# Query steps placed among key steps, and eight more blocks in the weight ring

**Trace summary.** How to read it: one execution, slowest core, us unless ns; L and a number is a source line. 1 busy time by engine, 2 the same in 40 slices (tenths; PEclk the granted TensorE clock), 3 DMA queues, 4 the chain that set the end, 5 groups by cost and what they waited for, 6 DMA issues and landing times. The chain is left out here.

```text
span 838.5 us, 10767 instructions; the slowest of 8 cores (832.7 to 838.5 us)
## 1 busy us (share of the span) xinstructions
PE 780.1 (93%) x4508; PEld 461.3 (55%) x4508; DVE 339.7 (41%) x564; ACT 276.0 (33%) x396; POOL 67.1 (8%) x34
## 2 busy tenths in 40 slices
PE   8999999999999999999999999999988999877585
PEld 4788888877787887874348733332322344221121
DVE  5645265337224365577523220501036457830200
ACT  5514275237323466675432122101210300141010
POOL 0000000001532223410000002000020000000000
PEclk9999999999999999999999999999999999989799
DMA  8935279329522121417993299999999999999996
GB/s 255 323 126 172 92 232 308 97 79 284 178 69 74 50 74 52 144 58 231 336 342 121 102 315 330 343 340 340 334 332 344 344 341 337 342 340 340 340 344 211
DMA packets 36712, 197.41 MB, mean 235 GB/s; under 512 B 3892, under 2 KB 6324, under 8 KB 19252
## 3 DMA queue, kind: packets, MB, share of 16 engines
q1 hardware_dynamic: 36664, 196.72, 70.6%
HBM read 196.18 MB, written 0.52 MB: 235 GB/s over the span
## 5 line engine op out<-in xcount | busy, mean ns | idle before, releaser
L589 PE MATMUL G<-x_hi,w_parts 128*128 128x512 f32 x512 | 164.4, 396 | 3.9 <-DVE w_parts L1269 2.0
L589 PE MATMUL G<-w_parts,x_hi 128*128 128x512 f32 x512 | 162.9, 400 | 4.3 <-DVE w_parts L1269 2.2
L967 ACT ACTIVATE w_parts<-w_raw 128x1024 fp32r<-128x1024 f32 x92 | 96.1, 1055 | 96.0 <-PE G L589 62.4
L1269 DVE TENSOR_TENSOR w_parts<-w_raw,w_parts 128x1024 fp32r<-128x1024 f32 x68 | 82.1, 1223 | 86.5 <-ACT w_parts L967 85.5
L589 PEld LDWEIGHTS G<-w_parts,x_hi 128*128 128x128 f32 x512 | 95.3, 189 | 29.6 <-DVE w_parts L1269 4.4
L589 PEld LDWEIGHTS G<-x_hi,w_parts 128*128 128x128 f32 x512 | 96.1, 188 | 27.2 <-issue 3.6
L589 PE MATMUL G<-w_parts,x_lo 128*128 128x512 f32 x256 | 100.4, 392 | 0.0
L589 PE MATMUL G<-x_lo,w_parts 128*128 128x512 f32 x256 | 99.7, 390 | 0.0
L589 PE MATMUL G<-w_more,a_whole 128*32 128x512 f32 (+2 forms) x388 | 79.7, 596 | 3.0 <-DMA w_more<-wall_in 2.0
L570 POOL TENSOR_TENSOR w_parts<-w_raw,w_parts 128x1024 fp32r<-128x1024 f32 x24 | 57.4, 2399 | 308.9 <-ACT w_parts L967 308.9
L589 PE MATMUL G<-w_raw,a_whole 128*32 128x512 f32 (+2 forms) x316 | 63.5, 596 | 2.1 <-DMA w_raw<-wall_in 2.1
(11 more groups left out here) (290 smaller groups left out, 736.0 us busy)
## 6 DMA issues: line engine op xcount, KB each, us to landing
w_more<-wall_in SPq DMA_DIRECT2D x73, 1024.0 KB, 13.2
w_raw<-wall_in SPq DMA_DIRECT2D x63, 1024.0 KB, 12.9
w_raw<-wall_in SPq DMA_DIRECT2D x88, 512.0 KB, 6.4
x_raw_a<-xT_in SPq DMA_DIRECT2D x4, 512.0 KB, 9.7
x_raw_b<-xT_in SPq DMA_DIRECT2D x4, 512.0 KB, 15.1
xq<-xT_in SPq DMA_DIRECT2D x1, 1024.0 KB, 10.0
XQ<-xq_in SPq DMA_DIRECT2D x1, 768.0 KB, 6.0
par<-par_in SPq DMA_DIRECT2D x1, 686.5 KB, 18.4
```

What stands on the lines that cost most here:

```text
L589: return pe.matmul(o, l, r, start=start, stop=stop)
L967: f(w_at(w_hi, PAIR[i], 0, W_COLS), w_whole(i, 0, W_COLS), ACT.Copy).then_inc(S("w_hi"), 1)
L1269: tt(w_at(w_lo, PAIR[i], 0, W_COLS), w_whole(i, 0, W_COLS), w_at(w_hi, PAIR[i], 0, W_COLS).bitcast(F), ALU.subtract).then_inc(S("w_lo_dve" ...
```

**Old kernel.**

| what | us |
|---|---|
| time, median of 3 runs | 843.28 (841.58 to 844.74) |
| the profiled execution's own time | 840.34 |
| its span, slowest core (core 2) | 838.5 |
| spans of the eight cores | 832.7 to 838.5 |
| TensorE busy with matmuls | 780.1 (93%) |
| VectorE busy | 339.7 (41%) |
| ScalarE busy | 276.0 (33%) |
| GpSimd busy | 67.1 (8%) |
| HBM read | 196.18 MB, 235 GB/s over the span |

**Reference program.**

```python
def _even_layer(x, w_in, ...):
    parts = jnp.split(x @ w_in, ...)
    nq, kc, vc, ks, vs, kw, vw, ng, nz, hq, hf, hi, hz = parts
    a = _nsa(nq, kc, vc, ks, vs, kw, vw, ng, ...)
    ...
    o = _hgrn2(hq, k, jnp.log(f), hi...)
    ...
    y = jnp.concatenate([a * jax.nn.silu(nz), o * jax.nn.silu(hz)], axis=-1)
    return y @ w_out

def _conv_layer(x, w_in, conv_w, conv_b, ln_g, ln_b, w_out):
    a, b, z = jnp.split(x @ w_in, 3, axis=-1)
    u = a * jax.nn.sigmoid(b)
    c = causal depthwise convolution of u with conv_w, + conv_b
    c = _layernorm(c, ln_g, ln_b)
    return (jax.nn.silu(c) * jax.nn.silu(z)) @ w_out

for each layer i:
    x = _layernorm(DEEPNORM_ALPHA * x + y, ...)
    x = x + (p[i] @ ple_w[i]) * jax.nn.sigmoid(x @ ple_gate_w[i])
```

**Modification.** The steps of nq0, nq1 and hq0 no longer stand as stages of their own: they follow key steps (ks1, kw0, kw1) and value steps (vsw), one to three at a time, and hq0 accumulates in the bank NT. Some small steps (FOLD_AT, GATES_AT, CMP_SCORES_AT) move with them, four small buffers move, and the first LEAD steps of hi0 are split on VectorE. From out0 on the ring gets eight more blocks, as four pairs: two blocks in the place of xq32, from the end of zs until the end of out0, and six in x_lo, each pair free once given steps of hi1 are done, one until the end of out0, two until gate0's step 20. The loads of XQ, of the norm's rows and of p_raw are issued some steps later.

```diff
-    + [(n, "keys") for n in ("ks1", "kw0", "kw1")] + [("w1v", "w1"), ("nq0", "tokens"), ("nq1", "tokens")]
-    + [("vsw", "values"), ("hq0", "tokens"), ("hq1", "tokens"), ("hi0", "values")]
+    + [(n, "keys") for n in ("ks1", "kw0", "kw1")] + [("w1v", "w1")]
+    + [("vsw", "values"), ("hq1", "tokens"), ("hi0", "values")]
...
+QUERIES_BEHIND = {("ks1", 0): ("nq0", 3), ("ks1", 1): ("nq0", 3), ("kw0", 0): ("nq0", 2),
+                  ("kw0", 1): ("nq1", 3), ("kw1", 0): ("nq1", 3), ("kw1", 1): ("nq1", 2)}
+QUERIES_BEHIND |= {("vsw", part): ("hq0", 1) for part in range(8)}
...
-            turn = 0
+            turn = NT - 1 if name == "vsw" else 0
...
+        for other in queries:
+
+            b = NT if other == "hq0" else turn % NT
+            banks[other], before[other, 0], user[b] = (b,), user[b], (other, 0)
+            turn += b < NT
...
-ON_POOL = [FIRST["hi0"] <= i < WIDE for i in range(STEPS)]
+ON_POOL = [FIRST["hi0"] + LEAD <= i < WIDE for i in range(STEPS)]
...
+TOKENS_PAIR, LOW_PAIRS = RAW + 2 * SPLIT, [RAW + 2 * SPLIT + 2 + 2 * j for j in range(3)]
+FREED_BY = {TOKENS_PAIR: LAST["zs"], LOW_PAIRS[0]: LAST["hi1"] - 6, LOW_PAIRS[1]: LAST["hi1"] - 4, LOW_PAIRS[2]: LAST["hi1"] - 2}
+BORROWED_TO = {TOKENS_PAIR: LAST["out0"], LOW_PAIRS[0]: LAST["out0"], LOW_PAIRS[1]: FIRST["gate0"] + 20, LOW_PAIRS[2]: FIRST["gate0"] + 20}
...
-    deep = wide[turn:] + wide[:turn] + high[0:2] + low[0:2]
+    assert turn == 0
+    queue = [wide[0], TOKENS_PAIR, wide[2], LOW_PAIRS[0], wide[4], LOW_PAIRS[1], wide[6], LOW_PAIRS[2], wide[8], high[0], low[0]]
...
-        slot.append(i % RAW if i < WIDE else wide[(i - WIDE) % len(wide)] if i < DEEP else deep[(i - DEEP) % len(deep)])
+        if i >= DEEP and i % 2 == 0:
+
+            while BORROWED_TO.get(queue[0], STEPS) < i:
+                queue.pop(0)
+            queue.append(queue.pop(0))
+        slot.append(i % RAW if i < WIDE else wide[(i - WIDE) % len(wide)] if i < DEEP else queue[-1] + i % 2)
         if slot[i] in landed_in:
             before_slot.append((landed_in[slot[i]], "landed"))
+        elif slot[i] - slot[i] % 2 in FREED_BY:
+            before_slot.append((FREED_BY[slot[i] - slot[i] % 2], "used"))
...
-FOLD_AT = FIRST["nq0"] + 2
+FOLD_AT = LAST["w1v"] + 3
 GELU_AT, CMP_AT, CMP_TAKE_AT = FOLD_AT + 1, FOLD_AT + 3, FOLD_AT + 4
-GATES_AT = FIRST["vsw"]
-CMP_SCORES_AT = GATES_AT + 2
+GATES_AT = CMP_TAKE_AT + 1
+CMP_SCORES_AT = FIRST["hi0"]
...
+        w_tokens = at(a_at + 4 * KC * P, "w_tokens", 2 * W_COLS)
+        w_low = at(x_at + 4 * KC * T, "w_low", 6 * W_COLS)
...
-                if i == FIRST["out0"] + 8:
+                if i == FIRST["out0"] + 18:
 
                     sp.wait_ge(*gemm_done(LAST["hi1"]))
                     sp.dma_start(XQ[:, :], xq).then_inc(S("xq_landed"), 16)
-                if i == FIRST["out0"] + 27:
+                if i == FIRST["ple0"] + 3:
                     sp.wait_ge(S("o_taken"), BATCHES)
                     sp.dma_start(p_raw[:, :], pT).then_inc(S("p_landed"), 16)
-                for l, at_ in enumerate((FIRST["out0"] + 9, FIRST["b0"] + 4)):
+                for l, at_ in enumerate((FIRST["out0"] + 19, FIRST["b0"] + 4)):
```

More of the change, by code:

```diff
@@ L97, in laid_out @@
         first[name] = len(work)
-        work += [(name, kind, part) for part in range(KINDS[kind])]
-        last[name] = len(work) - 1
+        queries = []
+        for part in range(KINDS[kind]):
+            work.append((name, kind, part))
+            last[name] = len(work) - 1
+            other, n = QUERIES_BEHIND.get((name, part), (None, 0))
+            if n and other not in first:
+                first[other] = len(work)
+                queries.append(other)
+            for _ in range(n):
+                work.append((other, "tokens", len([w for w in work if w[0] == other])))
+                last[other] = len(work) - 1
         if kind == "values":
             banks[name] = tuple(range(NT)) if name != "hi1" else (NT - 1,) + tuple(range(NT - 1))
-            turn = 0
+            turn = NT - 1 if name == "vsw" else 0
         elif kind == "mixed":
@@ L355, in build @@
         hidden = [at(a_at + 4096 + 1024 * n, f"hidden{n}", 2 * P) for n in range(2)]
[L356 to L359, removed]
+        gel_k = at(a_at + 6144, "gel_k", HALF)
+        gel_v = at(a_at + 6400, "gel_v", GROUPS * P)
+        w2_sb = at(a_at + 7424, "w2_sb", 2 * P)
+        fold = at(a_at + 8448, "fold", HALF)
         msk_f = at(a_at + 12288, "msk_f", MASKS)
@@ L468, in w_whole @@
                 return w_at(w_raw, SLOT[i], lo, cols)
-            return w_at(w_more, SLOT[i] - RAW, lo, cols)
+            if SLOT[i] < TOKENS_PAIR:
+                return w_at(w_more, SLOT[i] - RAW, lo, cols)
+            if SLOT[i] < LOW_PAIRS[0]:
+                return w_at(w_tokens, SLOT[i] - TOKENS_PAIR, lo, cols)
+            return w_at(w_low, SLOT[i] - LOW_PAIRS[0], lo, cols)
         def slot_left(i):
             n, kind = BEFORE_SLOT[i]
-            if kind == "parts":
+            if kind in ("parts", "used"):
                 return gemm_done(n)
@@ L793, in attention @@
                     pe.wait_ge(S("q_ready"), 2)
+                    pe.wait_ge(S("hq_staged"), 1)
                     for s in range(ROWSETS):
@@ L1799, in mixed_steps @@
         return np.stack([ab[:, 0], np.concatenate([zc[:, 0], zc[:, 1]], axis=2), ab[:, 1]], axis=1).reshape(-1, P, W_COLS)
-    ab = np.stack([row_steps(wb).reshape(NB, 8, P, W_COLS), row_steps(wa).reshape(NB, 8, P, W_COLS)], axis=1).reshape(-1, P, W_COLS)
-    ab = np.concatenate([mixed_steps(0), mixed_steps(1), ab[32:64], own_steps(wz)[16:32]])
     ple, gate = np.asarray(ple_w), np.asarray(ple_gate_w)
@@ L1805 @@
     z_steps = zs.reshape(KC, P, 2, W_COLS).transpose(0, 2, 1, 3).reshape(2 * KC, P, W_COLS)
-    wall = np.concatenate([
-        key_steps(w["kc"])[[0, 2, 1, 3]], key_steps(w["vc"]), key_steps(w["ks"])[:2], w1_steps(ev_cmp_w1_k), key_steps(w["ks"])[2:],
-        key_steps(w["kw"]), w1_steps(ev_cmp_w1_v), row_steps(w["nq"]), row_steps(np.concatenate([w["vs"], w["vw"]], axis=1)),
-        row_steps(w["hq"]), row_steps(w["hi"])[:8], key_steps(w["hf"]), z_steps, row_steps(w["hi"])[8:],
-        packed_steps(np.asarray(ev_w_out)[0]), packed_steps(ple[0]), packed_steps(gate[0]),
-        ab, own_steps(ple[1]), own_steps(np.asarray(od_w_out)[0]), own_steps(gate[1])])
+    keys = {n: key_steps(w[n]) for n in ("kc", "vc", "ks", "kw", "hf")}
+    steps = {f"{n}{j}": v[2 * j:2 * j + 2] for n, v in keys.items() for j in range(len(v) // 2)}
+    steps |= {"w1k": w1_steps(ev_cmp_w1_k), "w1v": w1_steps(ev_cmp_w1_v)}
+    rows = {"nq": w["nq"], "hq": w["hq"], "hi": w["hi"], "b": wb, "a": wa}
+    for n, v in rows.items():
+        each = row_steps(v)
+        steps |= {f"{n}{j}": each[8 * j:8 * j + 8] for j in range(len(each) // 8)}
+    steps |= {"vsw": row_steps(np.concatenate([w["vs"], w["vw"]], axis=1)), "zs": z_steps, "out0": packed_steps(np.asarray(ev_w_out)[0]),
+              "ple0": packed_steps(ple[0]), "gate0": packed_steps(gate[0])}
+    pairs = {"z": wz, "ple1_": ple[1], "out1_": np.asarray(od_w_out)[0], "gate1_": gate[1]}
+    for n, v in pairs.items():
+        each = own_steps(v)
+        steps |= {f"{n}{j}": each[len(each) // 2 * j:len(each) // 2 * (j + 1)] for j in range(PAIRS)}
+    steps |= {f"m{c}": mixed_steps(c) for c in range(PAIRS)}
+    wall = np.stack([steps[name][part] for name, _, part in WORK])
     def doubled(steps):
```

**Predicted.** The prediction took TensorE to bound the kernel up to about 440 us and the weight stream from 483 us on. It summed 843.3 - 12.3 + 2 - 0.5 to some 833 us, between 829 and 840.

**Outcome.** The kernel now needs 0.93% less time.

The changed kernel takes 834.38 us (833.44 to 834.99, 4 runs) against 842.73 us (841.58 to 844.74, 4 runs): ratio 0.9907, 95% interval 0.9889 to 0.9925. That is 7.8 us by the ratio (6.3 to 9.4). The profiled execution took 833.44 us; its cores span 824.4 to 831.7 us, and the slowest is core 1. In some executions of these kernels the cores of one die show a lower granted clock and the time is longer (936.69 us in one of the kernel before); ratios and intervals go by the other runs.

What follows compares the result with a forecast made beforehand.

Steps and rivals of the forecast that it cites:

- the ring's eight extra blocks: Weight stream from out0 on: 4.19 MB moved into the earlier gap, 12.3 us of later stream at 340 GB/s.
- the new order of the steps: Up to about 440 us, TensorE nearly always busy: moving nq and hq0 changes only their order, 0.5 us either way.
- Where the kernel is bound: TensorE bounds up to about 440 us; the weight stream from 483 to about 831 us, at 334 to 340 GB/s.
- The gap takes the blocks: Between 440 and 483 us the DMA's idle time, about 29 us, holds eight more blocks, 4.19 MB.
- The stream keeps its lead: Once ahead, the stream need not pause from 653 to 749 us and ends nearly 12.3 us earlier.
- the blocks' return: In gate0 the ring falls back to 14 and the stream may wait; with queue order, some 2 us lost.
- The strongest way to the other side: Token steps crowd split buffers and banks, key stage waits, stream stalls by its lead: 846 us; slower had chance 0.06.

**Why the prediction came near, and where two of its terms were wrong.**

The prediction said 833 us and the kernel takes 834.38. The total came near by luck, as two errors of opposite sign met: of the 10.8 us that were summed, 10.3 were given to the ring's eight extra blocks (12.3 less 2) and 0.5 to the new order of the steps, and the two turned out about equal. The order of the steps alone makes the kernel 4.5 us faster (ratio 0.9946, 0.9926 to 0.9967), the eight blocks alone 4.2 us (0.9950, 0.9934 to 0.9965), and both together 7.8 us (0.9907, 0.9889 to 0.9925). So the gain has two causes. With the new order TensorE loses about 5 us less ahead of the attention's first scores, and it starts m0, the first step of the second layer, at 580.3 us in place of 584.7 (medians of the eight cores; 580.2 with the order alone, 585.3 with the ring alone). The extra blocks give it nothing up to there; they spare it later waits on the weight stream, by what the ring still holds ahead at that time.

**Where the kernel is bound.** It was said that from 483 us on the weight stream sets the end. From about 600 us on this held: the last 80 us of the chain are again mostly DMA pieces (19.93 and 17.88 us among them), and from 630 us on the stream of the changed kernel moves 336 to 350 GB/s in stretches of 22 to 42 us. The Trainium skill, "Perfetto Trace Analysis", section Engine Utilization, gives 358 GB/s as a core's share of HBM when both cores of a pair draw on it; the trace agrees, with 340 GB/s in the kernel before and 336 in the changed one between 756 and 798 us, all eight cores at work.

Between 483 and 600 us it did not hold. The DMA of the kernel before is busy throughout there, but no wait of TensorE for a block is listed, in any of the eight cores; its first wait on the stream comes between 606.9 and 613.5 us. Its waits from 483 to 600 us, in core 2 of the kernel before (total us, times, longest us), are the same in every core of the changed kernel:

```profile
PE turn_scores L761 <- DVE y_tok L1575: 1.8, 1, 1.8
PE G L589 <- ACT x1w L1140: 0.8, 1, 0.8
PE G L589 <- ACT a_whole L1151: 0.7, 1, 0.7
PE turn_scores L761 <- DVE XQ L1635: 0.3, 1, 0.3
```

So blocks that land earlier in this stretch make nothing in it faster. They count only as far as they are still ahead when TensorE comes to wait for the stream. In the changed kernel its first wait on the stream comes between 624.8 and 630.2 us.

**The gap takes the blocks.** It was said that the eight blocks, 4.19 MB, find room in the DMA's idle time between 440 and 483 us. This held: the rates there rose from 133 and 100 to 235 and 197 GB/s, and the stream went from 4.1 to 18.7 us ahead of the kernel before.

**The stream keeps its lead: the step that failed.** It was said that the stream, once ahead, need not pause, and 2 us were taken off for the blocks' return. In fact 10.8 of the 18.7 us, and not 2, are gone once 125 MB have passed, all of it while the kernel before ran from about 495 to 600 us. Of the 14.6 us that the blocks brought, 3.8 remain. The prediction had looked only from 653 us on for a place where the stream might have to stop. The places that count come earlier, at the layer norm between ple0 and gate0 (no block fetched anew from 532 to 540 us) and at the gate before m0 (580 to 588 us). TensorE uses no block there for a while, although it looks busy: it multiplies par as a filler or waits. While it frees no slot, the stream can fill only the ring that there is, and by then the borrowed pairs are leaving it. TensorE in the changed kernel from the end of gate0 to the first block of m0:

```profile
579.61 1.98 PE L627 MATMUL G<-par 128*128 128x512 f32 x4
581.94 0.66 PE L799 MATMUL turn_scores<-par,XQ 128*128 128x128 f32 x4 [0.35 <-DVE XQ L1674]
583.27 2.00 PE L627 MATMUL G<-w_more,a_whole 128*32 128x512 f32 x16 [0.67 <-ACT a_whole L1190]
```

And the issues of the weight transfers in the same core (SyncE's queue: start, us from the first to the last of the group, instruction):

```profile
574.66 5.48 SPq L566 DMA_DIRECT2D w_raw<-wall_in  x3
587.82 7.94 SPq L566 DMA_DIRECT2D w_more<-wall_in  x4
```

The last issue before this stop ends at 580.14 us; the next comes 7.7 us later, when the first pair of m0 has been used. In between the DMA runs partly dry: from 580 to 590 us its share is 0.82, and from 530 to 550 us, around the first stop, 0.78. In the kernel before, transfers issued between 570 and 592 us landed 13.8 (w_raw) and 15.4 us (w_more) after their issue (medians); in the changed kernel it was 9.4 and 8.4 us. A queue of 13.8 to 15.4 us less a stop of 7.7 us leaves, as an estimate, 6 to 8 us at the most by which the stream could still get further ahead; 3.8 us were kept. This bound could have been read in the trace of the kernel before.

Two runs bear the cause out. With four extra blocks in place of eight the kernel is as fast (834.28 us, ratio 0.9913), though its ring brings 8.2 us in the gap in place of 14.6. With one pair of blocks more, lent from out0's end to the end of z1, the stream keeps 6.9 us of what the ring brought and not 3.8, more by the 3.1 us that two blocks take at 340 GB/s, and the kernel's ratio is 0.9868 (0.9841 to 0.9894); TensorE's first wait on the stream then comes at 714 us or later in every core. So what the ring can hold from out0's end on, while TensorE uses no block, decides, and the four blocks beyond that in the gap do not. No run separates the two stops, but the streams point to the later stretch. From 95 to 105 MB, around the first stop, the lead falls from 17.6 to 12.5 us with eight blocks and only from 9.5 to 9.2 with four; from there to 125 MB it falls to 7.9 and 6.3, and both have kept about the same of what their blocks brought.

**The order of the steps: a term mis-sized.** The new order was put at 0.5 us, from the 4.2 us of all waits on VectorE's split blocks; only 0.3 us of those lie in the part that changed places (core 2). The order alone measured 4.5 us. The main part is not VectorE's split. While nq and hq0 stood as stages of their own, TensorE waited in core 2 for a bank to be emptied (0.8 us on ScalarE's vsw, 0.8 on VectorE's stage), for GpSimd's first split of hi0 (0.5), once for VectorE's split (0.3) and once for a transpose's input (0.2); with the steps spread, and the first three steps of hi0 split on VectorE, none of these waits is left between 60 and 300 us. Which part of the gain the spread steps have and which part the three splits was not separated. The work between w1k and the first attention scores takes 147.47 us in place of 152.54 in this core, and 147.46 with the order alone.

The idle time that the view of waits counts is 2.6 us, the loss about 5. The kernel before around two of these waits, in core 2, shows why (start, length, instruction, and in brackets the idle time shown ahead of it and what ended it):

```profile
207.56 0.61 PE L589 MATMUL G<-w_parts,x_hi 128*128 128x512 f32 x2
208.02 0.39 PE L589 MATMUL G<-w_parts,x_lo 128*128 128x512 f32 x1
208.87 0.73 PE L589 MATMUL G<-w_parts,x_hi 128*128 128x512 f32 x2 [0.47 <-POOL w_parts L570]
209.44 0.39 PE L589 MATMUL G<-w_parts,x_lo 128*128 128x512 f32 x1
209.67 0.62 PE L589 MATMUL G<-w_parts,x_hi 128*128 128x512 f32 x2
210.13 0.40 PE L589 MATMUL G<-w_parts,x_lo 128*128 128x512 f32 x1
211.35 0.73 PE L589 MATMUL G<-w_parts,x_hi 128*128 128x512 f32 x2 [0.82 <-DVE stage L1336]
```

In step, a matmul starts every 0.23 us (two from 207.56 to 208.02) and yet each is shown 0.39 us long. So the start at 208.87 comes 0.85 us after the one before, 0.62 too late, where the row says 0.47; the pair behind it then takes 0.57 us to the next start and not 0.46. A wait here costs about 0.27 us more than it shows, and one shorter than 0.16 us would not show at all. With 0.27 us for each of the five, the 2.6 us become an estimated 3.9; the last us of the five was not traced to single instructions. The Trainium skill, "Perfetto Trace Analysis", section Identifying the Most-Contended Engine, says that the matmul busy share is no good measure of how close a kernel is to its roofline, because matmuls are pipelined; the trace agrees: from 68.5 to 221 us, in core 2, TensorE is busy for 149.83 of 152.5 us in the kernel before, which leaves 2.67 us idle, and the same work took 5.07 us less after the change.

**The strongest way to the other side** was that the token steps crowd the split buffers and that the stream then stalls as long as it was ahead, 846 us. The first half did not happen: no wait of TensorE is listed between 60 and 216 us in any core. The second did for the most part, but only down to the room that the ring keeps: 10.8 of 18.7 us.

**What to carry to other kernels.**

In this kernel the deeper prefetch ring was worth no more than the room left in the ring where TensorE last stopped using blocks before it came to wait for the stream. So before adding blocks, look for the first wait on the stream, go back to the last such stop ahead of it, take the time from issue to landing there and subtract the length of the stop; this bounds the gain from above. Short steps that load evictions and splits heavily may be better set between long ones, and what this gives is read from start to start of the matmuls, not from the idle time that the rows show. When two parts of a change act on different halves of the kernel, each needs its own run: the total alone would have confirmed a sum of which neither term was right.

**What the runs showed beyond that.**

What the stream keeps need not match the times closely: with the ring alone it was 2.0 us in the profiled execution and 4.2 us by the times.

The work from w1k to the first scores takes the same within 0.05 us in five of the eight cores of the changed kernel (147.47 to 147.52 us) and 1.6 us more in the other three (149.09 to 149.11). In core 0, one of the three, the granted clock is 0.57 from 164 to 168 us and 1.00 in the 4 us before and behind, and matmuls of 512 columns start every 0.43 us there in place of 0.23, so for most of these 4 us TensorE was at the lower of its two levels, 1.2 GHz. It was busy throughout the 4 us before, with short products of 48 and 24 columns (ng_parts) for most of them.
